# Products of the identity that nobody reads, placed in TensorE's waits

## What was changed

A function `kept_busy` issues `count` float32 products of the 128x128 identity with itself into a bank of PSUM that is free at that place; no instruction reads them. It is called in six places: after the sums of squares of the norms (three visits in the first block with 12, two in the second with 18), ahead of the turns of the attention (two visits, 14), after the last head of the attention (two, 8, behind an added wait for that head's eviction), ahead of the first spread of the recurrent branch (two, 9), and ahead of the last projection (two, 12). That makes thirteen visits and 158 products.

```diff
--- before.py
+++ after.py
@@ -457,6 +457,11 @@
 
     FLAT = PS[:, :, :].rearrange("p b n -> p (b n)")
 
+    def kept_busy(pe, count, bank=5):
+
+        for _ in range(count):
+            pe.matmul(PS[:, bank, 0:P], ident, ident, start=True, stop=True)
+
     def second_pe(pe, feature_unit, token_pair, units_begun):
         def layer(l):
             st, t0 = stages(l), l * T
@@ -470,6 +475,7 @@
             pe.wait_ge(sq_done, idx * KC + KC)
             pe.matmul(PS[:, 6, :] if l else PS[:, 6, T:2 * T], ones, SQ2[:, KC - 1, :] if l else SQ2[:, KC - 1, T:2 * T],
                       start=False, stop=True).then_inc(sum_done, 1)
+            kept_busy(pe, 18)
 
             def tokens(name, first):
                 with pe.Fori(0, 2) as i:
@@ -556,6 +562,7 @@
                 feature_unit(u, 0, 0, moving, n, bank=7 if x % 2 else 3)
 
             turn_banks = (4, 5, 6, (st["amerge"] + 2) % 4)
+            kept_busy(pe, 9)
             spread(0)
             head_scores(0)
             spread(1)
@@ -757,6 +764,7 @@
                 last.then_inc(f2, 1)
             looped(pe, st["cz"], 8, 4, lambda i, j: feature_unit(st["cz"], i, j, moving, n))
             merge("cmerge", 2)
+            kept_busy(pe, 12)
             looped(pe, st["out"], 8, 4, lambda i, j: feature_unit(st["out"], i, j, moving, n, (a_done, l * KC)))
 
         return layer
@@ -1824,6 +1832,8 @@
                     pe.wait_ge(sq_done, index * KC + k + 1)
                     last = pe.matmul(PS[:, 6, 0:T], ones, SQ[:, k, :], start=(k == 0), stop=(k == KC - 1))
                 last.then_inc(sum_done, 1)
+                if index:
+                    kept_busy(pe, 12)
 
             if l == 0:
                 for s in range(2):
@@ -1981,6 +1991,7 @@
                 score(i)
             pe.wait_ge(rot_read, 7 * (l + 1))
             pe.wait_ge(qs_read, l + 1)
+            kept_busy(pe, 14, 4)
             for i in range(8):
                 turn(i)
                 if i in (0, 2, 4, 5):
@@ -1991,6 +2002,8 @@
             weigh(7)
             modulate(at + 7)
             at += TURN_STEPS
+            pe.wait_ge(o_read, 8 * l + 8)
+            kept_busy(pe, 8, 6)
 
             for k in range(KC):
                 pe.wait_ge(o_scaled, 4 * l + k // 4 * 2 + 2)
```

## The program it belongs to

```python
for l in range(DEPTH):                                   # first block
    h = _rms(x, ln1[l]) * (1 + sc1) + sh1
    x = x + g1 * _mixing(h, w_in[l], ..., w_o[l], cos, sin)
    h = _rms(x, ln2[l]) * (1 + sc2) + sh2
    x = x + g2 * _swiglu(h, w_gate[l], w_up[l], w_down[l])
...
h = rmsnorm(x, norm_w) * (1.0 + scale) + shift           # second block, each layer
aq, ak, av, ag, ao, az, bq, bk, bv, bz, cu, cz, mg = split_cols(h @ w_in)
...
y = g_a * (y_a @ w_a_out) + g_b * (y_b @ w_b_out) + g_c * (y_c @ w_c_out)
x = x + gate * (y @ w_out)
```

## Where the time went without the edit

| what | value |
|---|---|
| median of three runs | 2421.45 us (2416.8 to 2423.66) |
| profiled execution | 2418.02 us, span 2416.2 us |
| TensorE busy | 2269.4 us, 94% of the span |
| VectorE, ScalarE, GpSimd busy | 50%, 47%, 30% |
| granted TensorE clock, mean of the span | 0.967 |
| granted clock in 412 to 419 us / 423 to 427 us (first-block norm) | 1.00 / 0.50 |
| granted clock in 2386 to 2390 us (last projection) | 0.50 |
| VectorE busy in 423 to 427 us and in 814 to 818 us (norms) | 4.00 us of 4 each |
| idle ahead of the head transposes (L2000), until VectorE | 6.4 us, 2 times, longest 3.5 |
| idle ahead of the first spread (L515), until VectorE | 6.1 us, 2 times, longest 3.0 |

### Its profile

How to read it: one execution, slowest core, us unless ns; L and a number is a source line. 1 busy time by engine, 2 the same in 40 slices (tenths; PEclk the granted TensorE clock), 3 DMA queues, 4 the chain that set the end, 5 groups by cost and what they waited for, 6 DMA issues and landing times.

```text
span 2416.2 us, 41496 instructions
## 1 busy us (share of the span) xinstructions
PE 2269.4 (94%) x14956; PEld 1968.0 (81%) x14956; DVE 1201.6 (50%) x2183; ACT 1125.2 (47%) x2323; POOL 724.8 (30%) x563
## 2 busy tenths in 40 slices
PE   6989999988999899999999889999989989998998
PEld 4858898867899797878888669888778989786998
DVE  3664445574435645551243655364365563436563
ACT  3464455454445535442364653232343564646553
POOL 1403454421555321112322002222222225221443
PEclk8989999988999999999999999999999999999999
DMA  7756876755976332223222102323223335221554
GB/s 280 249 192 195 297 219 196 240 181 172 298 264 193 108 106 69 62 70 95 79 70 79 35 27 80 97 68 96 87 74 105 102 101 170 87 79 61 157 164 132
DMA packets 159783, 328.51 MB, mean 136 GB/s; under 512 B 17696, under 2 KB 21024, under 8 KB 159520
## 3 DMA queue, kind: packets, MB, share of 16 engines
q1 hardware_dynamic: 159504, 325.80, 42.5%
q0 software_dynamic: 144, 0.85, 0.1%
HBM read 325.53 MB, written 1.05 MB: 135 GB/s over the span
## 4 chain that ended last, share of the span: by engine, by line
PE 65%; issue 18%; POOL 7%; DVE 5%; ACT 2%; DMA 1%; SPq 0%; POOLq 0%; DVEq 0%; ACTq 0%
PE PS L1743 13%; PE PS L1745 13%; PE PS L1744 13%; POOL WL L1660 6%; PE PS L1788 4%; PE PS L1789 4%; PE PS L1790 4%; DMA RAW<-stream 1%; POOL AR L1680 1%; PE PS L664 1%; PE PS L684 1%; PE PS L698 1%; PE PS L699 1%; PE PS L700 1%; PE PS L1757 1%
## 5 line engine op out<-in xcount | busy, mean ns | idle before, releaser
L1660 POOL TENSOR_TENSOR WL<-RAW,WH 128x512 fp32r<-128x512 f32 x468 | 646.7, 1383 | 1617.8 <-ACT WH L2038 1617.4
L1743 PE MATMUL PS<-AR,WH 128*128 128x256 f32 (+1 forms) x2624 | 860.8, 328 | 12.9 <-DVE AR L1531 7.7
L1744 PE MATMUL PS<-AR,WH 128*128 128x256 f32 (+1 forms) x2624 | 844.2, 322 | 0.0
L1745 PE MATMUL PS<-AR,WL 128*128 128x256 f32 (+1 forms) x2624 | 843.9, 322 | 0.0
L2038 ACT ACTIVATE WH<-RAW 128x512 fp32r<-128x512 f32 x936 | 556.4, 627 | 471.2 <-DMA RAW<-stream 277.2
L2287 DVE TENSOR_TENSOR WL<-RAW,WH 128x512 fp32r<-128x512 f32 x468 | 410.0, 876 | 592.4 <-ACT WH L2038 590.3
L1743 PEld LDWEIGHTS PS<-AR,WH 128*128 128x128 f32 x2624 | 497.2, 189 | 95.4 <-issue 39.8
L1744 PEld LDWEIGHTS PS<-AR,WH 128*128 128x128 f32 x2624 | 497.4, 190 | 41.6 <-issue 2.4
L1745 PEld LDWEIGHTS PS<-AR,WL 128*128 128x128 f32 x2624 | 497.0, 189 | 40.2
L1788 PE MATMUL PS<-WH,AR 128*128 128x256 f32 x768 | 219.5, 286 | 0.0
L1789 PE MATMUL PS<-WL,AR 128*128 128x256 f32 x768 | 216.3, 282 | 0.0
(11 more groups left out here) (300 smaller groups left out, 2952.2 us busy)
## 6 DMA issues: line engine op xcount, KB each, us to landing
RAW<-stream SPq DMA_DIRECT2D x936, 256.0 KB, 3.1
WORK<-mods SPq DMA_DIRECT2D x144, 512.0 KB, 6.3
C<-consts SPq DMA_DIRECT2D x1, 1088.0 KB, 14.7
XX<-xT SPq DMA_DIRECT2D x1, 1024.0 KB, 9.9
XX<-ctxT SPq DMA_DIRECT2D x1, 1024.0 KB, 6.0
outT<-XX SPq DMA_DIRECT2D x1, 1024.0 KB, 4.8
C<-consts POOLq DMA_DIRECT2D x1, 832.0 KB, 8.1
WORK<-lam SPq DMA_DIRECT2D x1, 256.0 KB, 8.1
```

What stands on the lines that cost most here:

```text
L1660: pool.tensor_tensor(WL[:, u % 4, cut, :], RAW[:, (2 * u + 1) % 4, :, :], WH[:, u % 4, cut, :].bitcast(f32), ALU.subtract).then_inc(lo_don ...
L1743: pe.matmul(out, WH[:, u % 4, k, :], moving[:, 0, k, :], start=(k == 0), stop=False)
L1744: pe.matmul(out, WH[:, u % 4, k, :], moving[:, 1, k, :], start=False, stop=False)
L1745: last = pe.matmul(out, WL[:, u % 4, k, :], moving[:, 0, k, :], start=False, stop=(k == KC - 1))
```

## On the chip

About level: a run takes 0.3% less time than it did.

The changed kernel took 2411.53 us (median; 2404.0 to 2416.7) beside 2418.47 us for the kernel before, timed again with it. The ratio is 0.997, with an interval of 0.996 to 0.998: about 7 us sooner (5 to 10), where some 18 us had been forecast. The profiled execution took 2408.26 us.

A forecast was written before the change was run, and what follows sets the result against it. TensorE, busy 94% of the span, was taken as the bound. Gains of 7.5 us, 10 less 2, and 6 (six visits at 1) made 21.5; less 3, from 2421.5, this gave 2403 us, range 2392 to 2417.

The forecast's parts named there:

- the products fit inside each gap of 3 to 6 us: At the filled TensorE gaps: eight to eighteen products make 1.9 to 4.3 us, fit inside and leave 1 to 2 us idle.
- +1 us of gain for each of these two visits: Ahead of the recurrent branch's first spread: 1 us gained per visit, though the work behind waits for other engines.
- the seven norms and projections: Three first-block norms gain 7.5 us; two second-block norms and two last projections gain 10 us less 2.
- 4 for the attention: At the attention and head-sum places, followed by work that waits for other engines: 1 us counted for each visit.
- 3 for places where the clock falls anyway: Over all thirteen visits: 3 us taken off the summed gain of 21.5 us for places where the clock still falls.
- the gap's cost lies behind it: Behind a norm's 4.40 us gap: 48 products take 8.35 us, partly at half clock, against 5.8 at full clock; 2.5 us lost.
- 2 us had been taken off: At the second-block norms: 2 us less gain because VectorE is fully busy feeding the norms.
- The rival of the forecast: All 158 products at half clock, about 68 us against 52 us of gaps, delay real work: 2437 us; slower given 0.06.
- the price that had been forecast: Each added f32 product of 128 columns, two records, costs 0.24 us at full clock.
- The clock was expected to hold through the 1 to 2 us of idle: Behind the filled gaps: the clock holds in most places, as it stayed at 1.00 through a 1.0 us gap before.

## Afterwards

### Why the size was wrong

**The main cause: nine of the products stood behind the wait that they were to fill.** The change moved the time by 7 us where 18 were forecast. At the first spread of the recurrent branch TensorE idles 3.03 us in each layer, before and after alike. The products begin when that idle ends, take 2.95 and 3.87 us, and delay the spread by 2.9 and 3.8. Of this 0.6 and 1.1 us come back in the stage behind, so the two visits cost 2.27 and 2.75 us net in the trace. With these products alone taken out the kernel took 2404.93 us, a ratio to the kernel before of 0.9938 against 0.997 with them; with them alone put into the kernel before it took 2420.03 us, a ratio of 1.0015 (interval 1.0001 to 1.0029).

**The step that failed** is that the products fit inside each gap of 3 to 6 us. That step compared the length of the products with the length of the gap, and not their place with the place of the wait. The idle was listed at the first matmul after it, the spread, while what waits are semaphore instructions some fifty lines further up in the program. The forecast booked +1 us of gain for each of these two visits; they lost 5 us together in the trace and some 8 us (interval 2 to 13) by the times. Of the 11 us between forecast and result this is 7 by the trace and 10 by the times (4 to 15 with the interval). The rest came near: 15.5 us were forecast for the seven norms and projections and 15 were measured, and 4 for the attention less 3 for places where the clock falls anyway stand against nothing that the times show.

**Right: the gap's cost lies behind it, and filling it removes that.** At a first-block norm 48 products took 5.78 us after the change instead of 8.35, with the granted clock at 1.00 (2.4 GHz) instead of 0.50 (1.2 GHz). The Trainium skill, "TensorE: Matmul & The Clock Gate", section "HAM oscillation — how this bites in real kernels", describes this pattern of a wait, there for DMA, that throttles the work behind it. This trace agrees, with 26 products at 0.218 us each and the following 22 at 0.121 each in the kernel before.

**Right in sum, in part by luck: norms and last projections.** The forecast gave 15.5 us for seven visits. A kernel with these seven visits alone took 2402.25 us, ratio 0.9938: 15 us. By the traces they gain 14.8 us: 2.2 to 2.7 for each norm of the first block, about 2.4 for each last projection, 0.9 and 1.65 for the norms of the second block. For these two norms 2 us had been taken off because VectorE is busy without pause there. The amount was near, the reason was wrong: at the norm of the second layer after the change the clock was 1.00 and TensorE's products of 512 columns came every 0.23 us without a wait, with VectorE as busy. What set the gain was the clock. At that norm there was less to win: in the kernel before only 3.5 us of half clock were left behind the gap (a product of 512 columns took 0.43 us in it). At the norm of the block's first layer 18 products left 2.15 us of idle, the granted clock fell to 0.50 again, and the gain was 0.9 us. In the kernel without the nine products at the spread only 0.68 us were left there, the clock held 1.00, and the same norm gained 2.45 us.

**Not shown: one microsecond for each of the attention's four visits.** In the first layer the stage gained 0.14 us in the trace. Its four transposes went from 1.08 to 0.66 us, and the wait for ScalarE that follows went from 0.61 to 1.85 us. Leaving these four visits out, with the wait added there, as well as the nine products gave the same ratio, 0.9938, as leaving out the nine alone. That comparison is good to some 6 us, so it cannot tell 4 us from nothing. Whether the second layer gains something is not settled.

**The rival of the forecast did not happen.** Products that start at half clock and overrun every gap would have made the kernel slower than before. At a first-block norm the 12 products took 2.84 us, 0.24 us each, the price that had been forecast. In three of the thirteen visits some ran slower: 3.57 us for 12 at the third norm of the first block that was filled, and 2.95 and 3.87 us for 9 at the recurrent branch, the last at 0.43 us each, behind a wait that they had not filled.

### What to carry to other kernels

Work that is to fill a wait has to be issued ahead of the wait instruction; the profile names the first instruction that was held up, so look in the program for where the semaphore is waited for. Fill a gap only where the work right behind it is what the end waits for: there a gap of 4 us cost 2.5 us more behind it, and where another engine ends the stage, the time won turned into the next wait: with the nine products moved ahead of the waits of the first spread, the wait behind it grew from 0.71 to 2.16 us, and the half clock came back behind that one. If a change has several places, compare the start of the same instruction in both traces, place by place: gains and losses that a median adds up stand apart there.

### What was not expected of the hardware

The clock was expected to hold through the 1 to 2 us of idle that the products leave, and mostly it did. With 12 products in 4.2 us at a first-block norm it held 1.00 through the 1.35 us that remained, and at the norm of the second block's second layer through 1.61 us. With the nine products moved ahead of the waits of the first spread, 1.02 us remained and they took 2.17 us, at the full-clock price of 0.24 us each.

Not expected was how little more idle changed this. At the norm of the second block's first layer 18 products took 4.18 us and left 2.15 us of idle in the change, 2.06 us with the nine products moved, and 2.00 us with the seven visits alone. In all three traces the granted clock fell to 0.50 within about 1 us of the end of that idle (807.5 to 810.7 us in the change), and the norm gained only 0.9 us. In the kernel without the nine products the 18 took 5.22 us, in part at half clock, and left 0.68 us: there the clock held 1.00 behind them, and the gain was 2.45 us. These are four traces of one place, not a limit.
